# Two-layer gMLP/Conformer trunk with grouped experts on eight cores: weight requests spread over the experts' turns, and four small changes of order in the mixer

### What does this kernel compute?

```python
for l in range(2):                                  # DEPTH
    z = x @ w_in[l] + b_in[l]                        # 1024 -> 2048: u, v, a, g of 512 each
    y_a = gelu(u) * (tril(w_s) @ norm(gelu(v)) + b_s)  # chunks of 128 positions, 4 heads
    h   = a * sigmoid(g)
    y_b = silu(group_norm(causal_depthwise_conv(h, width=31) + conv_b))
    x = layer_norm(ALPHA * x + concat(y_a, y_b) @ w_out[l] + b_out[l])
    scores = softmax(x @ w_router)                   # 16 experts in 4 groups
    # best group by the sum of its top-2, then the top-2 experts in it, gates renormalised
    ffn = sum over the 2 chosen e: gate_e * (silu(x @ w_gate[l, e]) * (x @ w_up[l, e])) @ w_down[l, e]
    x = layer_norm(ALPHA * x + ffn)
```

### What does the change do?

Five things. (1) GpSimd's `load_unit` in the experts' part asks for one unit in a turn (`WALK`) where turns 1, 4, 7 and 10 asked for three, and ahead of that turn's scatter-add. (2) SyncE's reads of converted units begin once the slots' tokens are known (`tcol_`). (3) In layer 2, four of the mixer's weight units are asked for after its row tiles 0 to 2 are there (two of them) and in turn 0 (two more), and not at the end of the experts; the convolution of block 1's first channels comes ahead of block 2's projection. (4) ScalarE squares the second convolution before it casts the second tile. (5) The groups of blocks routed together are (0), (1, 2), (3, 4, 5), (6, 7), (8); after the last block, `route_c` comes behind the second tile's norm.

```diff
-GROUPS = ((0,), (1, 2, 3), (4, 5, 6), (7,), (8,))
-SLOTTED = {3: (0,), 6: (1, 2), 7: (3,), 9: (4, 5, 6), 10: (7,)}
+GROUPS = ((0,), (1, 2), (3, 4, 5), (6, 7), (8,))
+SLOTTED = {3: (0,), 5: (1, 2), 8: (3, 4), 9: (5, 6, 7)}
+WALK = {1: 18, 2: 19, 3: 20, 4: 27, 5: 28, 6: 29, 7: 36, 8: 37, 9: 38, 10: 45, 11: 46, 12: 47}
# tensor_program, mixer
+                    if (l, i) == (1, 1):
+                        conv(l, i, 0)
                     if blk(i + 1):
                         p_proj(l, i + 1, 0)
...
-                    if full(l, i):
+                    if full(l, i) and (l, i) != (1, 1):
                         conv(l, i, 0)
# scalar_program, mixer
+                    if full(l, i):
+                        square(l, i, 1)
                     if full(l, i - 1) and BLOCKS[i - 1][1] > 1:
                         cast_x1(l, i - 1, 1)
-                    if full(l, i):
-                        square(l, i, 1)
# vector_program, mixer
                     for g in groups:
-                        if GROUPS[g][-1] + 2 == i:
+                        if GROUPS[g][-1] + 2 == i and i <= LAST:
                             route_c(l, g)
                     if full(l, i - 1) and BLOCKS[i - 1][1] > 1:
                         norm1(l, i - 1, 1)
+                    for g in groups:
+                        if GROUPS[g][-1] + 2 == i and i > LAST:
+                            route_c(l, g)
# gpsimd_program, mixer
                 staged = 0
+                if l == 1:
+                    pool.wait_ge(*at("xl", 1, 2))
+                    load_mixer(1, 3)
+                    load_mixer(1, 2)
...
+                    if l == 1 and i == 0:
+                        load_mixer(1, 4)
+                        load_mixer(1, 5)
# gpsimd_program, experts
-                    for m in range(3):
-                        u = 3 * (e + 5) + m
-                        if m == 2:
-                            scatter_add(l, e)
-                        if u < 3 * NE:
-                            if u // 3 not in STAGED:
-                                load_unit(l, u)
+                    if e in WALK:
+                        load_unit(l, WALK[e])
+                    scatter_add(l, e)
                     if l + 1 < DEPTH and e == 13:
                         load_mixer(l + 1, 0)
                         load_mixer(l + 1, 1)
-                if l + 1 < DEPTH:
-                    for q in (3, 2, 4, 5):
-                        load_mixer(l + 1, q)
# sync_program
             def experts(l):
+                sp.wait_ge(*at("tcol_", l))
                 for u in staged_units:
```

### What did one profiled run look like?

One profiled execution on the slowest core, in us unless ns is written; L12 is line 12 of the kernel. 1 busy time (PEld: TensorE's weight loads), 2 busy tenths in 40 slices (PEclk: granted clock), 3 DMA queues, 4 the chain that ended last, 5 costly groups with the idle time before them and its releaser, 6 DMA issues.

```text
span 1832.8 us, 29479 instructions; the slowest of 8 cores (1791.7 to 1832.8 us)
## 1 busy us (share of the span) xinstructions
PE 1310.0 (71%) x9572; PEld 942.5 (51%) x9572; DVE 836.0 (46%) x1985; ACT 582.5 (32%) x916; POOL 637.0 (35%) x760
## 2 busy tenths in 40 slices
PE   2998998997348559668339999799952848558920
PEld 2777777765235335445127777477631536335510
DVE  5464575566422223425254666764653213213337
ACT  3353454443012212122024555344320213113225
POOL 4233323413334324333123333253243325225323
PEclk8899999988569779889769999899865879779975
DMA  9899997947589898796659899647194998899575
GB/s 192 156 136 139 134 144 116 106 80 145 87 178 227 213 224 172 170 205 126 120 152 135 111 145 150 149 51 127 47 175 110 215 228 197 203 224 169 100 193 227
DMA packets 65156, 283.08 MB, mean 154 GB/s; under 512 B 17503, under 2 KB 19031, under 8 KB 49612
## 3 DMA queue, kind: packets, MB, share of 16 engines
q0 software_dynamic: 34560, 164.11, 59.1%
q1 hardware_dynamic: 30156, 116.42, 20.6%
q10 hardware_dynamic: 256, 0.20, 0.0%
HBM read 333.82 MB, written 135.17 MB: 256 GB/s over the span
## 4 chain that ended last, share of the span: by engine, by line
PE 47%; DMA 23%; DVE 12%; issue 9%; POOL 4%; ACT 3%; SPq 1%; DVEq 1%; POOLq 0%; ACTq 0%
DMA arena<-x1b,tcol 20%; PE ps L534 11%; PE ps L747 5%; PE ps L606 4%; PE ps L580 4%; PE ps L484 3%; PE ps L486 3%; PE ps L702 3%; PE ps L705 3%; DVE arena L1046 3%; PE ps L690 2%; PE ps L513 2%; PE ps L499 2%; PE ps L595 2%; DVE rsc L1049 2%
## 5 line engine op out<-in xcount | busy, mean ns | idle before, releaser
L1792 POOL DMA_INDIRECT x1d<-arena,tcol x96 | 154.1, 1606 | 403.5 <-ACT arena L990 302.0
L534 PE MATMUL ps<-arena 128*128 128x256 bf16 (+1 forms) x2108 | 240.2, 276 | 0.0
L534 PEld LDWEIGHTS ps<-arena 128*128 128x128 bf16 x2108 | 204.6, 100 | 29.7
L702 PE MATMUL ps<-arena 128*128 128x384 bf16 (+1 forms) x1024 | 167.6, 308 | 27.3 <-DVE arena L1049 18.3
L1574 POOL TENSOR_TENSOR lnr<-lnmv,mhalf 128x1 f32<-128x1 f32 x66 | 83.2, 1261 | 282.9 <-DVE lnmv L1042 252.6
L690 PE MATMUL ps<-identb,arena 128*128 128x128 bf16 x768 | 64.2, 252 | 161.5 <-DMA arena<-x1b,tcol 161.4
L705 PE MATMUL ps<-arena 128*128 128x384 bf16 (+1 forms) x1024 | 166.5, 307 | 5.1 <-issue 5.1
L1049 DVE TENSOR_TENSOR arena<-arena,ps 128x384 bf16<-128x384 f32 x128 | 70.6, 553 | 213.8 <-PE ps L705 213.7
L580 PE MATMUL ps<-arena 128*128 128x512 bf16 x528 | 132.1, 395 | 17.2 <-DVE arena L1046 17.0
L690 PEld LDWEIGHTS ps<-identb,arena 128*128 128x128 bf16 x768 | 57.2, 114 | 169.0 <-issue 167.4
L702 PEld LDWEIGHTS ps<-arena 128*128 128x128 bf16 x1024 | 100.9, 100 | 75.2 <-issue 32.7
(11 more groups left out here) (185 smaller groups left out, 2178.9 us busy)
## 6 DMA issues: line engine op xcount, KB each, us to landing
arena<-wst SPq DMA_DIRECT2D x48, 1024.0 KB, 17.4
x1d<-arena SPq DMA_DIRECT2D x33, 512.0 KB, 19.7
arena<-x1d SPq DMA_DIRECT2D x33, 512.0 KB, 14.5
wst<-w_gate POOLq DMA_DIRECT2D x16, 1024.0 KB, 15.6
wst<-w_up POOLq DMA_DIRECT2D x16, 1024.0 KB, 23.8
wst<-w_down POOLq DMA_DIRECT2D x16, 1024.0 KB, 30.0
arena<-w_gate POOLq DMA_DIRECT2D x16, 1024.0 KB, 15.7
arena<-w_up POOLq DMA_DIRECT2D x16, 1024.0 KB, 21.4
```

Of the source, the lines that this page charges most:

```text
L534: ins = pe.matmul(ps[:, bank, q * 256:q * 256 + n], M.Dk[cc][:, k, :], M.hb[b % 2][:, cc, k:k + n], start=k == 0, stop=k == CW - 1)
L702: ins = pe.matmul(ps[:, pg, 0:n], Wg[:, k, fc * 128:(fc + 1) * 128], xg[:, k, 0:n], start=k == 0, stop=k == 7)
L1792: pool.indirect_dma_start(out=x1d, out_offset=bass.IndirectOffsetOnAxis(ap=tcol[:, q:q + 1], axis=0), in_=yo_b[n % NYO], in_offset=None, b ...
```

### What were the times without the change?

| | before |
|---|---|
| median of three runs | 1844.15 us |
| the profiled execution's own time | 1834.39 us |
| its span, slowest core (5) | 1832.8 us (the cores: 1791.7 to 1832.8) |
| PE busy | 1310.0 us, 71% |
| DVE / ACT / POOL busy | 836.0 / 582.5 / 637.0 us |
| software DMA queue | 164.11 MB, 59.1% of the engines' span |
| hardware DMA queue of SyncE and ScalarE | 116.42 MB, 20.6% |
| chain that ended last | PE 47%, DMA 23%, DVE 12%, issue 9% |

### What did the forecast say?

DMA engines were taken to bound the experts' part. Terms 24 - 6 + 7 + 7 + 3 + 6 = 41 us were cut to about 26, as byte-bound stretches give part back: 1818 us, range 1785 to 1843.

### Did it help?

Run time went down by 1.5%.

The changed kernel takes 1823.64 us at the median against 1845.02 us for the kernel before; the ratio of the two is 0.9848, 95% interval 0.9809 to 0.9887, which is 28 us of 1845 (0.0152 x 1845; 21 to 35 us by the interval). The two medians lie 21.4 us apart, at the lower end of that. Times are medians of all runs, while ratios and intervals leave out the runs in which a die was in the chip's slower state. The span of the changed kernel on its slowest core is 1822.0 us, the other cores 1783.6 to 1819.1.

A forecast was written before the change was run, and what follows sets the result against it.

The forecast's parts named there:

- ScalarE's square: Mixer, second convolution's square moved ahead of the cast: touches TensorE waits of 24.0 us in all, counted as 3 us gained.
- the convolution: Layer 2's start: moved ahead, it fills one gap where TensorE waits for ScalarE's casts (63.7 us in all), gaining 7 us.
- the hold on SyncE's reads: Experts' start: slots' read quicker by perhaps 5 us a layer, 3 MB starting later; minus 3 us a layer net.
- the even spread of the weight requests: Experts' part: one unit a turn evens out the gathers' queue, gaining about 12 us a layer, 24 in all.
- the 39.25 us of DMA in the chain: Layer 1's experts, 643 to 683 us: taken as one of TensorE's waits for gathered rows, 161.4 us in all.
- the last loads filling engines that stand free under the last experts: End of layer 1's experts: 60 us at DMA share 0.58 leave 25 us of DMA time unused for the last loads.
- The seam: Between layers: row tiles' read, 12.92 us beside four weight loads, expected at 6 without them, so 7 us less.
- The second tile's norm ahead of the last routing step: In the drain, norm before route_c: 3 us a layer gained, 6 in all.

### Why was the prediction right in sum, and where it failed?

The forecast was 1818 us (1785 to 1843) and faster; measured were 1823.64 us and a ratio of 0.9848, so 28 us less by the ratio and 21 by the medians, where 26 were forecast. That the two lie so close is luck. The forecast's terms added up to 41 us and were cut to 26 by judgement. Among them were one of the wrong sign (ScalarE's square), one that gave 1.4 us for 7 (the convolution) and an undersized loss (the hold on SyncE's reads); against them stood an undersized gain (the even spread of the weight requests).

**The main cause is the even spread of GpSimd's weight requests.** With three 1 MB units in one turn again and the rest of the change kept, the kernel took 1855.51 us, ratio 1.0048 (1.0012 to 1.0085) for 0.9848: 37 us more, and slower than the kernel before. Layer 1's experts take 355.5 us with one unit a turn and 378.3 with three, layer 2's 334.6 and 342.4. The forecast had 12 us a layer, 24 in all; the stretches show 22.8 and 7.8, 31 in all, and why layer 2 gains so much less is open. That the experts are bound by the DMA engines, and that a gather waits when loads stand ahead of it in the queue, was right: TensorE's waits for gathered rows were 111 to 139 us over the cores with one unit a turn and 152 to 166 with three. One reading behind it was not: the 39.25 us of DMA in the chain were taken for a wait of TensorE, which idled only for the last 20.9 of them (its longest wait anywhere was 26.5 us).

**Where that gain lies was mostly missed.** The forecast had the last loads filling engines that stand free under the last experts. Some of that happened: in the last 60 us of layer 1's experts the DMA share, the median of eight cores, is 0.65 with one unit a turn, 0.54 with three and 0.53 before, which is 7 us of DMA time. The larger part lies in the middle. In the four stretches of 60 us that follow the first, the medians are 0.98 to 1.01 with one unit a turn and 0.89 to 0.94 with three, some 20 us of DMA time. The two stretches that the forecast looked at ahead of the last one read 0.94 and 0.92, and it did not count the rest of them as room. Why the engines stand partly free there with three requests at once no run shows; that nobody has a request out while TensorE waits for a gather would explain it.

**The hold on SyncE's reads: sign right, sizes too small.** The forecast gained 5 us a layer on the slots' read and lost 8, net minus 3. Without the hold and with the rest of the change kept, the kernel took 1807.81 us, ratio 0.9779, 12.7 us less. Against that run the slots' read gains 7.4 us in layer 1 (10.1 to 2.7) and 3.7 in layer 2, and the experts lose 13.5 and 10.4, near the forecast's upper bound of 14 us from the bytes, of which it had expected a part to return. Against the kernel before the slots' read gained only 1.2 us in layer 1 (3.9 to 2.7) and 4.0 in layer 2: the forecast started from 10.34 us on one core, and only two of the eight cores had so long a read there. On that core the bulk reads also began 12 us ahead of the slots' transposes, where the median is 2. The trace agrees with a rule of the Trainium skill, "DMA: Bandwidth & Descriptors", section "Issuing engines are not separate DMA queues": transfers started by any engine end up on the same 16 DMA engines and interleave. Beside SyncE's bulk reads the slots' read took 10.1 us for 2.7, and the bulk reads put off are work that the same engines must do later.

**The seam: one term right, one wrong.** With the four weight loads put back ahead of layer 2's first rows, the stretch to its first convolution took 68.8 us for 61.8: 7 us, as forecast (the kernel's ratio says 9, with an interval that overlaps the changed kernel's). The convolution moved ahead was given 7 us more, for filling a gap in which TensorE waits for ScalarE's casts. Of the 10.0 us that remain between 78.8 and 68.8, 8.6 is only that the projection of block 2 (964.35 to 972.96 us on core 5 before) now comes behind the convolution, so about 1.4 us are gained. This is read from the traces; no run took that move out alone. The waits are at the transposes, which stand ahead of both in TensorE's order, and they are still there:

```profile
942.93 1.01 PE L469 MATMUL ps<-identb,arena 128*128 128x128 bf16 x8 [7.78 <-ACT arena L901]
947.68 1.01 PE L469 MATMUL ps<-identb,arena 128*128 128x128 bf16 x8 [3.74 <-ACT arena L901]
948.49 7.74 PE L536 MATMUL ps<-arena 128*128 128x256 bf16 x47
```

**The square moved ahead had the wrong sign.** It was to give 3 us. With ScalarE's old order put back alone the kernel took 1804.29 us, ratio 0.9768: by the ratios the move costs 14.8 us, and layer 1's mixer alone is 11.5 us shorter without it. The forecast had seen that the cast is delayed when it was ready; in the turn that was looked at, it was ready and had run under the end of the convolution for nothing. Behind the square it pushes the next eviction, and TensorE waits 1.30 us in each turn, where with the old order it waits 0.5 to 0.9. That alone is about 3 us in layer 1. But in 16 of 24 such turns the granted clock fell to 0.50 behind the pause, mostly for 6.8 us, and a turn then takes 47.8 us for 44.5. With seven extra matmuls in the pause and the late eviction kept, the clock fell in 3 of 24 and layer 1's mixer was 8.6 us shorter. The forecast's sum had no term for the clock. The Trainium skill, "TensorE: Matmul & The Clock Gate", section "A second HAM failure mode: psum-queue depth-cycling", describes a like case in another kernel: frequent micro-idles between groups of matmuls, there from cycling through PSUM banks, make the gate swing between half and full rate. Here the trace shows swings between the same two levels behind single pauses of 1.30 us, and in the run with the old order behind 0.89 us too.

**The second tile's norm ahead of the last routing step**, 3 us a layer in the forecast, was not tried alone. In layer 1 no gain shows: with only ScalarE's old order put back, so with the norm and the groups as changed, the slots' read starts at 511.1 us, and before the change it started at 510.2. The routing groups, which the forecast gave no term, moved the time by 3 us when they were put back, within the uncertainty. Taken out one at a time, walk and seam are worth 37 and 9 us, and square, hold and groups cost 15, 13 and 3, which leaves 15 us of gain where 28 were measured. The other 13 belong to the norm's place, the convolution, effects that depend on one another, or the width of these ratios (0.4 to 0.9% each side); the runs do not divide them.

### What carries over to other kernels?

When gathers and bulk loads share a queue in a stretch bound by DMA, look at the DMA share in every slice of the stretch, up to its last instruction, and on several cores: here a share of 0.89 to 0.94 in the middle rose to 0.98 to 1.01 when the requests were spread evenly. Bulk reads held back until a stretch that is already full are paid there nearly in full; here 3 MB held back by the wait cost 10 to 14 us a layer and gave 4 to 7. A wait read on the slowest core can be that core's own (10.34 us where the median core had 3.9), so read it on all of them. Before an instruction is moved ahead on a helper engine, see what it ran under: a cast of 1.06 us that was free under a convolution cost 11.5 us in one mixer when it went behind it.

### What was not expected of the hardware?

A pause of 1.30 us, with small matmuls around it, cost up to 3.4 us a turn, because the granted clock fell from 1.00 to 0.50 behind it: the next eight 128x256 matmuls took 1.91 us for 1.04. It is not the same in every execution of that stretch; of eight cores with the same program and the same 1.3 us pause, six show the turn of block 5 at 47.8 us and two at 44.5. Nor is there a length of pause that decides it: behind 0.89 us in the turn of block 6 the clock stayed at 1.00 on seven cores in the kernel before, and fell on all eight with the change kept but for ScalarE's order. Matmuls without use in that pause (seven of 65x512) paid for themselves in layer 1's mixer.
